# Feed-forward norm factor applied behind the up-projection, in a hybrid decoder layer on eight cores

## The chip, the cores and the metric

The kernel runs on the 8 cores of one Trainium2 chip, all with the same program. Time is device microseconds of the slowest core. Each core has TensorE (PE), VectorE (DVE), ScalarE (ACT), GpSimd (POOL) and SyncE (SP), which issues every DMA of this kernel.

## The reference, cut to what matters

One layer: a token mixer (attention beside a state-space mixer), then a gated feed-forward part with a causal depthwise convolution of width 3. D is 1024, the hidden width D_FF is 2816, everything float32.

```python
def rms_norm(x, gain):
    y = xf * lax.rsqrt(jnp.mean(xf * xf, axis=-1, keepdims=True) + EPS)
    return y * gain

def conv_ffn(h, w_up, conv_w, conv_b, w_down):
    u = causal_dwconv(h @ w_up, conv_w, conv_b)
    g, v = jnp.split(u, 2, axis=-1)
    return (jax.nn.silu(g) * v) @ w_down

    mix = jnp.concatenate([rms_norm(attn, attn_out_norm), ssm], axis=-1) @ w_out
    h = h + rms_norm(mix, norm_mix_post)
    hn = rms_norm(h, norm_ffn_pre)
    h = h + rms_norm(conv_ffn(hn, w_up, conv_w, conv_b, w_down), norm_ffn_post)
```

The factor rsqrt(mean h^2 + EPS) is one number per token. The up-projection is linear, so the factor may be applied to its input or to its result.

## The kernel before, in words

Each core owns 64 tokens and works on a window of 66 (two more for the convolution). The parts that need all 528 tokens it computes for itself; from the output projection on it has only its window. Activations lie transposed: 128 channels on the partitions, tokens along the free axis.

**Weights.** They come as blocks of 128 x 1024 float32 (512 KB), 118 in all, in the order of the list STREAM. SP issues them in that order (`load`, line 401). Each goes to a home, a 4 KB line per partition: 16 in a ring, the others laid over buffers that have been read for the last time (kinds "early", "part", "late", "x", "conv"). `plan()` (line 93) gives every block its home by the place in STREAM at which it becomes free. Before SP issues block i it waits until the home is free, and until block i - QUEUED has landed (line 421), with QUEUED = 3. The "x" homes lie over the split input x_hi and x_lo, which the scores' helpers (kv_tok_hi, kv_tok_lo, probs_t, probs) take over after the last input projection, xs7; before the change all seven are free only after the last latent_out.

**Attention's end and output projection.** PE multiplies 16 blocks out8 to out15 and out0 to out7 into PSUM banks 6 and 7 (`out_block`, line 1581).

**Norm of the mix and the feed-forward norm** (lines 741 to 751, 1147 to 1168, 1644 to 1649). ACT squares bank 6 and bank 7 (the second after DVE's first gain multiply), PE sums the squares with a matrix of ones, ACT makes the factor (Ln, Exp). DVE then makes h1 = mix x gain x factor + x in two halves of 4 channel tiles, h1_gained = h1 x gain of the next norm, ACT squares h1, DVE adds the squares over the tiles (`added`, line 1060), PE sums them with ones, ACT makes the second factor, and DVE multiplies x2 = h1_gained x factor. The up-projection waits for x2.

**Feed-forward part** (lines 1651 to 1700 on PE). There are 11 chunks. Chunk c multiplies four blocks up(4c) to up(4c+3), each two of the eight contraction tiles, into one PSUM bank of four output tiles (two gate, two value). Down blocks of earlier chunks stand between them: the order is up, up, dn(2c-3), up, up, dn(2c-2). After chunk 1 PE turns h1 back to token rows in bank 6 (line 1692), and ACT copies it to h1_own. Behind each chunk ACT does the first tap of the convolution from PSUM (`first_taps`, line 754), DVE the other two taps (`ffn_chunk`, line 1170), ACT the tanh, DVE the gate (`gate`, line 1188), and the result `act` is what the down blocks multiply. The last chunk spreads over two PSUM banks and is done in two halves (`last_tile`, `last_gate`).

**End** (from line 787 on ACT, 1233 on DVE, 1701 on PE): squares of the result, sums, factor, result x gain x factor + h1_own, out.

Of the kernel before, what the change touches and what calls it, by code (L numbers as in the profile page):

```python
# [7 lines left out]
F32R = mybir.dt.float32r  # L8
BF16 = mybir.dt.bfloat16
ALU = mybir.AluOpType  # L10
# [67 lines left out]
       for name in [f"up{4 * c}", f"up{4 * c + 1}"] + [f"dn{2 * c - 3}"] * (c > 1) + [f"up{4 * c + 2}", f"up{4 * c + 3}"]  # L78
       + [f"dn{2 * c - 2}"] * (c > 0)]
# [8 lines left out]
KINDS = (("ring", SLOTS), ("early", 4), ("part", PARTS), ("late", 6), ("x", 7), ("conv", 2))  # L88
HOMES = [(kind, i) for kind, n in KINDS for i in range(n)]
# [3 lines left out]
def plan():  # L93

    free = {h: -1 for h in HOMES}
    for h in HOMES:
# [10 lines left out]
        if kind in ("x", "conv"):  # L107
            free[h] = AT["uv0"] + 0.5 + i / 100
    homes = []
# [8 lines left out]
QUEUED = 3  # L118
# [9 lines left out]
def layer(nc, x_t, x_win, weights, vectors, skip, gains, cos, sin, rope_win, score_mask, y_t):  # L128
    with ExitStack() as ctx:
# [21 lines left out]
        def over(name, shape, start, limit, dt=F32):  # L151
# [90 lines left out]
        h1_g = over("h1_gained", [P, KD, WIN], o_qlat + TB, top[0])  # L242
        h1_own = over("h1_own", [2 * OWN, D // 2], o_qlat, top[0])
# [85 lines left out]
        s_own, s_ownc = sem("h1_turned"), sem("h1_own_ready")  # L329
        s_tap, s_fconv, s_fth, s_actf = (  # L330
            sem(n) for n in ("first_taps", "ffn_conv", "ffn_tanh", "act_ready"))
# [3 lines left out]
        def up_bank(c, t):  # L335

            return UP_BANKS[(c + (t % 2 if c == UPC - 1 else 0)) % 4]
# [62 lines left out]
        def _(sp):  # L400
            def load(i):
# [4 lines left out]
                else:  # L406
# [42 lines left out]
            after_latent = PLAN.index(HOME_AT["x", 0]) + 1  # L449
            for i in range(AT["B1"], after_y):  # L450
                load(i)
# [67 lines left out]
        def _(act):  # L519
# [223 lines left out]
            act.wait_ge(s_mg, 1)  # L743
# [3 lines left out]
            for a in range(2):  # L747
                act.wait_ge(s_h1, a + 1)
# [5 lines left out]
            def first_taps(b):  # L754

                act.wait_ge(*used(f"up{4 * b + 3}"))
# [1055 lines left out]
```

## Time and profile before

| | |
|---|---|
| median of the runs | 285.71 us (285.37 to 287.75) |
| the profiled execution | 285.78 us |
| its span on core 1, the slowest | 284.0 us, mean granted clock 0.930 |
| spans of the other cores | 278.9 to 282.8 us |
| core 4 | 278.9 us, mean granted clock 0.974 |
| core 5 | 280.7 us, mean granted clock 0.978 |
| PE | 253.7 us busy (89%), 3927 matmuls and as many weight loads |
| DVE, ACT | 146.3 us (52%), 89.6 us (32%) |
| read from HBM | 64.41 MB per core |

A span runs from the first to the last instruction of a core. PE's busy time is modelled from pipelined matmuls. The granted clock is the share of TensorE's full speed that the chip allows.

### The profile page before, as it was taken

How to read it: one execution, taken by the hardware profiler on the slowest of the kernel's cores; microseconds unless marked ns; L12 is line 12 of the kernel's file. 1: busy time of each engine (PE TensorE's matmuls, PEld its weight loads, DVE VectorE, ACT ScalarE, POOL GpSimd, SP SyncE). 2: the span in 40 equal slices, each digit the busy share in tenths (PEclk: the TensorE clock that was granted, in tenths of full speed). 3: DMA queues.
4: the chain of work that ended last, by engine and by line, in shares of the span. 5: the costliest groups of instructions: out<-in, count | busy, mean ns of one | idle time of the engine just before them, and what ended most of it. 6: DMA issues, size and time to landing. Idle time of an engine off the chain costs nothing.

```text
span 284.0 us, 8861 instructions; the slowest of 8 cores (278.9 to 284.0 us)
## 1 busy us (share of the span) xinstructions
PE 253.7 (89%) x3927; PEld 235.1 (83%) x3927; DVE 146.3 (52%) x309; ACT 89.6 (32%) x193; POOL 8.7 (3%) x33
## 2 busy tenths in 40 slices
PE   0689999998999989999989999884699999999981
PEld 0589999898999989999977899773689999999960
DVE  1593565697748388476983931304232334433332
ACT  3690630823222133221372421203240332222241
POOL 8102000000000000000000000000000000000000
PEclk9999999997999999999999999999598888888886
DMA  6997898957987723649804648799789888899921
GB/s 145 293 259 222 273 274 290 261 159 234 272 282 237 231 69 128 224 157 284 294 12 148 177 166 289 253 296 286 256 272 318 276 274 307 267 286 277 295 110 37
DMA packets 20419, 65.25 MB, mean 230 GB/s; under 512 B 3411, under 2 KB 3803, under 8 KB 20381
## 3 DMA queue, kind: packets, MB, share of 16 engines
q1 hardware_dynamic: 20381, 64.68, 72.4%
q8 instruction: 31, 0.51, 0.7%
q14 instruction: 7, 0.06, 0.1%
HBM read 64.41 MB, written 0.26 MB: 228 GB/s over the span
## 4 chain that ended last, share of the span: by engine, by line
PE 72%; DVE 13%; ACT 5%; DMA 3%; issue 3%; SPq 1%; DVEq 0%
PE ps L1268 29%; PE ps L1259 8%; PE ps L1260 7%; PE ps L1261 7%; PE ps L1674 7%; DMA x<-x_t_d 3%; PE ps L1249 3%; PE ps L1481 3%; DVE conv L891 2%; DVE weights_lo L812 1%; PE ps L1561 1%; PE ps L1534 1%; DVE q_squares L1060 1%; PE ps L1392 1%; PE ps L1563 1%
## 5 line engine op out<-in xcount | busy, mean ns | idle before, releaser
L1259 PE MATMUL ps<-x_hi,weights_hi 128*128 128x264 f32 (+1 forms) x208 | 64.8, 311 | 10.4 <-DVE weights_lo L812 9.3
L1260 PE MATMUL ps<-x_lo,weights_hi 128*128 128x264 f32 (+1 forms) x208 | 61.7, 297 | 0.0
L1261 PE MATMUL ps<-x_hi,weights_lo 128*128 128x264 f32 (+1 forms) x208 | 61.5, 296 | 0.0
L1268 PEld LDWEIGHTS ps<-x_t,block 128*64 128x64 f32 x1408 | 56.9, 156 | 2.4 <-issue 1.4
L1268 PE MATMUL ps<-x_t,block 128*64 128x66 f32 x1408 | 56.3, 244 | 1.3 <-DVE x_t L1167 1.3
L1259 PEld LDWEIGHTS ps<-x_hi,weights_hi 128*128 128x128 f32 (+1 forms) x208 | 40.8, 196 | 13.3 <-issue 9.4
L1260 PEld LDWEIGHTS ps<-x_lo,weights_hi 128*128 128x128 f32 (+1 forms) x208 | 41.0, 197 | 0.1
L1261 PEld LDWEIGHTS ps<-x_hi,weights_lo 128*128 128x128 f32 (+1 forms) x208 | 40.7, 196 | 0.0
L1674 PE MATMUL ps<-block,act 128*64 128x256 f32 x176 | 30.8, 438 | 1.3 <-DVE act L1223 0.9
L1179 DVE SCALAR_TENSOR_TENSOR ffn_conv<-ps,halved_gate_taps,ffn_conv 128x64 f32<-128x64 f32 x40 | 9.5, 280 | 40.5 <-ACT ffn_conv L766 40.1
L891 DVE SCALAR_TENSOR_TENSOR conv<-xpad,halved_taps,conv 128x528 f32<-128x528 f32 x30 | 23.1, 769 | 1.1
L1674 PEld LDWEIGHTS ps<-block,act 128*64 128x64 f32 x176 | 17.5, 155 | 5.4 <-DVE act L1223 2.0
L766 ACT ACTIVATE ffn_conv<-ps,halved_gate_taps 128x64 f32<-128x64 f32 x22 | 7.8, 401 | 35.2 <-PE ps L1268 35.2
L588 ACT ACTIVATE tanh_conv<-conv 128x528 f32<-128x528 f32 x10 | 6.5, 645 | 36.1 <-DVE conv L891 36.1
L812 DVE TENSOR_TENSOR weights_lo<-block,weights_hi 128x1024 fp32r<-128x1024 f32 (+1 forms) x13 | 15.5, 1189 | 4.0 <-ACT weights_hi L537 3.9
L1268 PE MATMUL ps<-x_window_normed,block 128*64 128x66 f32 (+1 forms) x416 | 13.8, 224 | 0.0
L537 ACT ACTIVATE weights_hi<-block 128x1024 fp32r<-128x1024 f32 (+1 forms) x13 | 13.3, 1024 | 0.9 <-DMA block<-w_kd_d 0.9
L1268 PEld LDWEIGHTS ps<-x_window_normed,block 128*64 128x64 f32 x416 | 12.8, 137 | 1.0 <-issue 0.5
L868 DVE TENSOR_TENSOR xpad<-ps,rstd_b 128x528 f32<-128x528 f32 x10 | 7.0, 702 | 7.7 <-PE ps L1261 7.7
L821 DVE SCALAR_TENSOR_TENSOR x_lo<-x,vec,x_hi 128x528 fp32r<-128x528 f32 x8 | 6.7, 840 | 8.2 <-ACT x_hi L549 8.2
L1268 PE MATMUL ps<-attn_t,block 128*64 128x66 f32 x256 | 7.9, 222 | 2.2 <-issue 2.0
L1268 PEld LDWEIGHTS ps<-attn_t,block 128*64 128x64 f32 x256 | 7.7, 138 | 2.4 <-issue 2.1
(228 smaller groups left out, 350.2 us busy)
## 6 DMA issues: line engine op xcount, KB each, us to landing
block<-w_up_d SPq DMA_DIRECT2D x44, 512.0 KB, 5.4
block<-w_dn_d SPq DMA_DIRECT2D x22, 512.0 KB, 5.4
block<-w_out_d SPq DMA_DIRECT2D x16, 512.0 KB, 5.1
block<-w_xs_d SPq DMA_DIRECT2D x8, 512.0 KB, 5.5
block<-w_z_d SPq DMA_DIRECT2D x8, 512.0 KB, 5.4
x<-x_t_d SPq DMA_DIRECT2D x8, 264.0 KB, 8.4
block<-w_uq_d SPq DMA_DIRECT2D x4, 512.0 KB, 5.5
block<-w_q_d SPq DMA_DIRECT2D x4, 384.0 KB, 9.8
```

Source lines behind the costliest of these rows:

```text
L537: sc.activation(part_of(name)[:, 0:w], block_of(name), ACT.Copy).then_inc(s_hi, 1)
L766: sc.activation(dst[:, i, :], src[:, i * WIN + 2:i * WIN + 2 + OWN], ACT.Identity, scale=w, bias=bias)\
L812: ve.tensor_tensor(lower_of(name), block_of(name), part_of(name)[:, 0:w].bitcast(F32), ALU.subtract).then_inc(s_lo, 1)
L891: ins = ve.scalar_tensor_tensor(cvt, xpad[b][:, t:t + TOK], tap(t), cvt, ALU.mult, ALU.add)
L1179: ins = ve.scalar_tensor_tensor(dst[:, i, :], src[:, i * WIN + t:i * WIN + t + OWN], w, dst[:, i, :], ALU.mult, ALU.add)
L1249: return nc.tensor.transpose(out_ap, in_ap, ident[0:k, 0:k])
L1259: mm(out, hi[:, w], xhi[:, k, c0:c1], start=k == 0, stop=False)
L1260: mm(out, hi[:, w], xlo[:, k, c0:c1], start=False, stop=False)
L1261: ins = mm(out, lo[:, w], xhi[:, k, c0:c1], start=False, stop=k == KD - 1)
L1268: ins = mm(ps[h * OWN:(h + 1) * OWN, bank, c:c + width], w[:, h * OWN:(h + 1) * OWN], rhs, start=start, stop=stop, skip_group_check=True)
L1481: ins = mm(ps[:, 5, 2 * P:4 * P], b_tok[:, t, g * STATE:(g + 1) * STATE], xdte[:, t, :], start=t == 0, stop=t == PAST - 1)
L1674: ins = mm(ps[h * OWN:(h + 1) * OWN, p, 0:c1 - c0], act_t[:, j, :], w[:, h * BANK + c0:h * BANK + c1], start=j == 0, stop=j == KF - 1)
```

## The change

- The factor of the feed-forward norm leaves x2: x2 is now h1 x gain. DVE multiplies each chunk's PSUM bank (4 tiles x 66 tokens) by the factor into an SBUF buffer up_f, and all taps of the convolution read from there.
- h1 and x2 are made in quarters of two channel tiles, and each up block of chunk 0 waits only for its quarter. The sum of h1's squares on PE stands between up1 and up2.
- ACT's second square of the mix waits for the last output block, no longer for DVE; DVE's gain multiplies come each after ACT's square of the same bank.
- The turn of h1 to token rows moves to the end: one half behind the down block 19, one behind the last. DVE reads it from PSUM; the copy h1_own is gone.
- The last chunk uses one bank; its down block 17 moves behind the last up block, in STREAM too.
- In the memory plan kv_tok_lo moves to the end of the x region, so that home x6 is free after xs7, and homes x4 and x5 after the last turn of the probabilities and ssm_t.
- From the first up block on, SP waits for the landing of block i - 4 in place of i - 3.

The diff, cut to its core:

```diff
-       for name in [f"up{4 * c}", f"up{4 * c + 1}"] + [f"dn{2 * c - 3}"] * (c > 1) + [f"up{4 * c + 2}", f"up{4 * c + 3}"]
-       + [f"dn{2 * c - 2}"] * (c > 0)]
+       for name in [f"up{4 * c}", f"up{4 * c + 1}"] + [f"dn{2 * c - 3}"] * (1 < c < UPC - 1)
+       + [f"up{4 * c + 2}", f"up{4 * c + 3}"] + [f"dn{2 * c - 3}"] * (c == UPC - 1) + [f"dn{2 * c - 2}"] * (c > 0)]
...
+X_PROBS, X_FREE = (4, 5), 6
...
+        if h in (("x", i) for i in X_PROBS):
+            free[h] = AT["out10"] + 0.5 + i / 100
+        if h == ("x", X_FREE):
+            free[h] = AT["xs7"] + 0.4
...
-QUEUED = 3
+QUEUED, QUEUED_FFN = 3, 4
...
-        o_probs = o_x + 2 * 4 * KEYT * R_KV
+        o_probs = o_x + 4 * KEYT * R_KV
+        o_short = o_x + X_PROBS[0] * LINE
         kv_tok_hi = over("kv_tok_hi", [P, KEYT, R_KV], o_x, o_probs, F32R)
-        kv_tok_lo = over("kv_tok_lo", [P, KEYT, R_KV], o_x + 4 * KEYT * R_KV, o_probs, F32R)
-        probs_t = over("probs_t", [P, KEYT, ROWS], o_probs, o_part, F32R)
-        probs = [over(f"probs_{i}", [RW, TOK], o_probs + (5 + i) * TB, o_part) for i in range(2)]
-        assert o_probs + 7 * TB <= o_x + 7 * LINE
-        xs_d = over("xs_skipped", [P, XT, WIN], o_x + 7 * LINE + 64, o_part)
+        kv_tok_lo = over("kv_tok_lo", [P, KEYT, R_KV], o_x + 7 * LINE, o_part, F32R)
...
+        up_f = [over(f"up_factored_{i}", [P, 4, WIN], o, o_qlat) for i, o in enumerate((o_at + 1024, o_kvhi + TB))]
...
-                    if kind in ("x", "conv"):
+                    if kind == "x" and n_home == X_FREE:
+                        sp.wait_ge(*used("xs7"))
+                    elif kind == "x" and n_home in X_PROBS:
+                        sp.wait_ge(s_T, RT)
+                        sp.wait_ge(s_ssm, 1)
+                    elif kind in ("x", "conv"):
...
-                    sp.wait_ge(*landed(STREAM[i - QUEUED][0]))
+                    sp.wait_ge(*landed(STREAM[i - (QUEUED if i < FFN else QUEUED_FFN)][0]))
...
-            act.wait_ge(s_mg, 1)
+            act.wait_ge(*used("out7"))
...
-                act.wait_ge(s_h1, a + 1)
+                act.wait_ge(s_h1, 2 * a + 2)
...
-                act.wait_ge(*used(f"up{4 * b + 3}"))
+                act.wait_ge(s_upf, b + 1)
...
+            for c in range(UPC - 1):
                 first_taps(c)
-                if c == 2:
-                    act.wait_ge(s_own, 1)
-                    sc.activation(h1_own[:, :], ps[:, 6, :], ACT.Copy).then_inc(s_ownc, 1)
+                act.wait_ge(s_fconv, c + 1)
+                sc.activation(th[c % 2][:, :, :], cv[c % 2][:, 0:2, :], ACT.Tanh).then_inc(s_fth, 1)
+            first_taps(UPC - 1)
...
-            gained(half_of(mix_g, 1), bank_of(1), gain_c, 4).then_inc(s_mg, 1)
-            dve.wait_ge(s_nsq, 3)
-            gained(half_of(mix_g, 0), bank_of(0), gain_c, 0).then_inc(s_mg, 1)
+            for a in range(2):
+                dve.wait_ge(s_nsq, 3 + a)
+                gained(half_of(mix_g, a), bank_of(a), gain_c, 4 * a).then_inc(s_mg, 1)
             dve.wait_ge(s_rn, 3)
             dve.wait_ge(s_mg, 2)
             dve.wait_ge(s_xw, 16)
-            for a in range(2):
-                step(ve.tensor_tensor(half_of(h1, a), half_of(mix_g, a), over_t(factor[:, WIN:2 * WIN], 4), ALU.mult))
+            def quarter_of(ap, i):
+                return ap[:, 2 * i:2 * i + 2, :]
+
+            for i in range(4):
+                step(ve.tensor_tensor(quarter_of(h1, i), quarter_of(mix_g, i), over_t(factor[:, WIN:2 * WIN], 2), ALU.mult))
                 done()
-                ve.tensor_tensor(half_of(h1, a), half_of(h1, a), half_of(x_own, a), ALU.add).then_inc(s_h1, 1)
-            dve.wait_ge(s_h1, 2)
-            for a in range(2):
-                step(gained(half_of(h1_g, a), half_of(h1, a), vec[:, V_FF:V_FF + KD], 4 * a))
+                ve.tensor_tensor(quarter_of(h1, i), quarter_of(h1, i), quarter_of(x_own, i), ALU.add).then_inc(s_h1, 1)
+                dve.wait_ge(s_h1, i + 1)
+                gained(quarter_of(x2, i), quarter_of(h1, i), vec[:, V_FF:V_FF + KD], 2 * i).then_inc(s_x2, 1)
             dve.wait_ge(s_nsq, 6)
             added(h1_sq[:, :, :], red[:, 0:WIN]).then_inc(s_red, 1)
             dve.wait_ge(s_rn, 4)
-            done()
-            for a in range(2):
-                ve.tensor_tensor(half_of(x2, a), half_of(h1_g, a), over_t(factor[:, 0:WIN], 4), ALU.mult)\
-                    .then_inc(s_x2, 1)
+
+            def with_factor(b):
+
+                dve.wait_ge(*used(f"up{4 * b + 3}"))
+                if b >= 2:
+                    dve.wait_ge(s_fconv, b - 1)
+                ve.tensor_tensor(up_f[b % 2][:, :, :], ps[:, UP_BANKS[b % 4], 0:4 * WIN].rearrange("p (t q) -> p t q", q=WIN),
+                                 over_t(factor[:, 0:WIN], 4), ALU.mult).then_inc(s_upf, 1)
...
-            dve.wait_ge(s_ownc, 1)
+            dve.wait_ge(s_own, 2)
...
-            pe.wait_ge(s_red, 3)
-            halves(1, 0, WIN, ones, red[:, 0:WIN], True, True).then_inc(s_nss, 1)
...
-                    pe.wait_ge(s_fconv, c - 3 + (c == UPC - 1))
+                    pe.wait_ge(s_upf, c - 3)
...
-                    if c == 0 and i % 2 == 0:
-                        pe.wait_ge(s_x2, i // 2 + 1)
+                    if c == 0:
+                        pe.wait_ge(s_x2, i + 1)
...
+                if c == 0:
+                    pe.wait_ge(s_red, 3)
+                    halves(1, 0, WIN, ones, red[:, 0:WIN], True, True).then_inc(s_nss, 1)
+                if 1 < c < UPC - 1:
                     down_block(2 * c - 3)
                 up(c, (2, 3))
+                if c == UPC - 1:
+                    down_block(2 * c - 3)
                 if c > 0:
                     down_block(2 * c - 2)
-                if c == 1:
-                    for a in range(2):
-                        for t in range(4):
-                            ins = mm(ps[a * OWN:(a + 1) * OWN, 6, t * P:(t + 1) * P], h1[:, 4 * a + t, HALO:WIN],
-                                     ident[:, :], start=True, stop=True)
-                    ins.then_inc(s_own, 1)
+            def own_rows(a):
+                for t in range(4):
+                    ins = mm(ps[a * OWN:(a + 1) * OWN, 6, t * P:(t + 1) * P], h1[:, 4 * a + t, HALO:WIN],
+                             ident[:, :], start=True, stop=True)
+                ins.then_inc(s_own, 1)
+
             down_block(KF - 3)
+            own_rows(0)
             pe.wait_ge(s_actf, UPC)
             down(KF - 2, (0, 1)).then_inc(s_used, 1)
             pe.wait_ge(s_actf, UPC + 1)
             down(KF - 1, (0,)).then_inc(s_down, 1)
             down(KF - 1, (1,)).then_inc(s_used, 1)
+            own_rows(1)
```

## Rows read from the trace of the kernel before

**Rows 1.** Timeline of core 1, from the mix's norm to the first up block; start us, us, engine.

```profile
194.51 0.39 ACT L744 ACTIVATE mix_squares<-ps 128x264 f32<-128x264 f32 x1 [0.61 <-DVE mix_gained L1126]
...
196.33 0.43 DVE L1156 TENSOR_TENSOR h<-mix_gained,norm_factors 128x264 f32<-128x264 f32 x1 [1.51 <-ACT norm_factors L543]
196.80 0.43 DVE L1158 TENSOR_TENSOR h<-h,x_window 128x264 f32<-128x264 f32 x1
197.15 0.43 DVE L1156 TENSOR_TENSOR h<-mix_gained,norm_factors 128x264 f32<-128x264 f32 x1
...
198.08 0.42 ACT L749 ACTIVATE attn_squares<-h 128x264 f32<-128x264 f32 x1 [0.39 <-DVE h L1158]
...
198.77 1.09 DVE L1060 TENSOR_REDUCE q_squares<-attn_squares 128x66 f32<-128x528 f32 x1
...
199.92 0.49 PE L1268 MATMUL ps<-q_squares,ones 128*64 128x66 f32 x4 [4.27 <-DVE q_squares L1060]
...
201.68 9.65 PE L1268 MATMUL ps<-x_t,block 128*64 128x66 f32 x256 [1.27 <-DVE x_t L1167]
```

**Rows 2.** Chain of waits of core 1, feed-forward part; start us, us, what.

```profile
201.68 5.85 PE ps L1268 x128
...
211.68 1.28 PE ps L1674 x8
212.95 1.22 PE ps L1692 x13
...
217.67 2.13 PE ps L1268 x60
...
220.91 2.13 PE ps L1268 x60
```

**Rows 3.** Windows of core 1, PE: stretch, us, PE busy, clock, DMA share, GB/s.

```profile
198.90:202.30 3.40, 1.11 (x16) 0.50 0.72 222
```

**Rows 4.** Timeline of core 1 at the end.

```profile
271.85 0.41 ACT L766 ACTIVATE ffn_conv<-ps,halved_gate_taps 128x64 f32<-128x64 f32 x1 [3.05 <-PE ps L1268]
...
274.43 1.28 PE L1674 MATMUL ps<-block,act 128*64 128x256 f32 x8 [0.52 <-DVE act L1223]
...
276.13 1.28 PE L1674 MATMUL ps<-block,act 128*64 128x256 f32 x8 [0.42 <-DVE act L1223]
...
277.99 0.69 PE L1703 MATMUL ps<-stat,same_token 128*128 128x1 f32 x4 [0.57 <-ACT junk L789]
```

**Rows 5.** Core 1's weight DMAs on SP's timeline, their landing (240 to 270), and windows.

```profile
168.89 1.26 SPq L422 DMA_DIRECT2D block<-w_up_d  x2
...
262.20 5.78 SPq L422 DMA_DIRECT2D block<-w_dn_d  x4
...
DMA to landing us min/median/max: 4.4/5.3/7.0
...
125.00:135.00 10.00, 10.00 (x128) 9.55 (x127) 6.47 (x10) 1.56 (x4) 0.00 (x0) 1.00 0.91 308
...
225.00:265.00 40.00, 40.00 (x904) 37.91 (x902) 13.81 (x60) 9.61 (x30) 0.00 (x0) 0.81 0.90 286
```

**Rows 6.** Code: page's instruction queue; PE's waits on cores 1, 4, 5; core 4's timeline.

```profile
q8 instruction: 31, 0.51, 0.7%
...
PE ps L1268 <- issue: 2.0, 1, 2.0
...
PE ps L1268 <- issue: 5.3, 7, 1.3
...
PE ps L1674 <- DMA block<-w_dn_d: 2.5, 3, 1.5
...
243.49 0.34 PE L1268 MATMUL ps<-x_t,block 128*64 128x66 f32 x5 [0.76 <-issue]
...
249.99 0.86 PE L1268 MATMUL ps<-x_t,block 128*64 128x66 f32 x21 [1.28 <-issue]
```

More of the change, by code:

```diff
@@ L208, in layer @@
         dt_b = over("dt_b", [SH, TOK], o_tr + 7 * TB, top[0])
-        o_probs = o_x + 2 * 4 * KEYT * R_KV
+        o_probs = o_x + 4 * KEYT * R_KV
+        o_short = o_x + X_PROBS[0] * LINE
         kv_tok_hi = over("kv_tok_hi", [P, KEYT, R_KV], o_x, o_probs, F32R)
-        kv_tok_lo = over("kv_tok_lo", [P, KEYT, R_KV], o_x + 4 * KEYT * R_KV, o_probs, F32R)
-        probs_t = over("probs_t", [P, KEYT, ROWS], o_probs, o_part, F32R)
-        probs = [over(f"probs_{i}", [RW, TOK], o_probs + (5 + i) * TB, o_part) for i in range(2)]
-        assert o_probs + 7 * TB <= o_x + 7 * LINE
-        xs_d = over("xs_skipped", [P, XT, WIN], o_x + 7 * LINE + 64, o_part)
+        kv_tok_lo = over("kv_tok_lo", [P, KEYT, R_KV], o_x + 7 * LINE, o_part, F32R)
+        probs_t = over("probs_t", [P, KEYT, ROWS], o_probs, o_short, F32R)
+        xs_d = over("xs_skipped", [P, XT, WIN], o_short, o_part)
+        probs = [over(f"probs_{i}", [RW, TOK], o_short + (1 + i) * TB, o_part) for i in range(2)]
+        assert o_probs + 4 * KEYT * ROWS <= o_short and 3 * TB <= 2 * LINE
         o_at = top[0]
@@ L449, in _ @@
             after_latent = PLAN.index(HOME_AT["x", 0]) + 1
+            assert after_y < after_latent
             for i in range(AT["B1"], after_y):
@@ L764, in first_taps @@
                                 vec[:, V_FB + KF + j:V_FB + KF + j + 1]))
-                    src = ps[:, up_bank(b, i), :]
-                    sc.activation(dst[:, i, :], src[:, i * WIN + 2:i * WIN + 2 + OWN], ACT.Identity, scale=w, bias=bias)\
+                    sc.activation(dst[:, i, :], src[:, i, 2:2 + OWN], ACT.Identity, scale=w, bias=bias)\
                         .then_inc(s_tap, 1)
-            for c in range(UPC):
-                if c:
-                    b = c - 1
-                    act.wait_ge(s_fconv, b + 1)
-                    if b >= 2:
-                        act.wait_ge(s_actf, b - 1)
-                    sc.activation(th[b % 2][:, :, :], cv[b % 2][:, 0:2, :], ACT.Tanh).then_inc(s_fth, 1)
+            for c in range(UPC - 1):
                 first_taps(c)
-                if c == 2:
-                    act.wait_ge(s_own, 1)
-                    sc.activation(h1_own[:, :], ps[:, 6, :], ACT.Copy).then_inc(s_ownc, 1)
+                act.wait_ge(s_fconv, c + 1)
+                sc.activation(th[c % 2][:, :, :], cv[c % 2][:, 0:2, :], ACT.Tanh).then_inc(s_fth, 1)
+            first_taps(UPC - 1)
             for i in range(2):
@@ L782, in _ @@
                 act.wait_ge(s_fconv, UPC + i)
-                act.wait_ge(s_actf, b - 1)
                 sc.activation(th[b % 2][:, i, :], cv[b % 2][:, i, :], ACT.Tanh).then_inc(s_fth, 1)
@@ L1225, in _ @@
             for c in range(UPC - 1):
+                with_factor(c)
                 ffn_chunk(c)
                 gate(c)
+            with_factor(UPC - 1)
             last_tile(0)
@@ L1663, in up @@
                             c0 = kk * BANK + t * P
-                            ins = halves(up_bank(c, t), t * WIN, WIN, w[:, c0:c0 + P], x2[:, 2 * i + kk, :],
-                                         i == 0 and kk == 0 and t <= (c == UPC - 1), i == 3 and kk == 1)
+                            ins = halves(UP_BANKS[c % 4], t * WIN, WIN, w[:, c0:c0 + P], x2[:, 2 * i + kk, :],
+                                         i == 0 and kk == 0 and t == 0, i == 3 and kk == 1)
                     ins.then_inc(s_used, 1)
```

23 lines of the change are left out of this document (9 added, 14 removed).

## Prediction

> **What bounds the kernel now.** I read the page first: PE is busy 89% of the span, DMA engines about as much in the last third. Then the chain of waits, which says what PE stood still for. In the feed-forward part (from 201.68 on core 1, the slowest) the chain is PE alone: two up blocks and one down block every 220.91 - 217.67 = 3.24 us, so 1.08 us a block [rows 2]. PE waits for no weight there. Ahead of it lies the one large hole: after the squares of the mix PE has nothing until 199.92 (4.27 idle), does 0.49 us of sums, and idles 1.27 more until the normed x2 is there [rows 1]. In that hole, behind the 4.27 us of idling, the granted clock fell from 1.00 (2.4 GHz) to 0.50, the 1.2 GHz level [rows 3], and so the first four up blocks (x128) took 5.85 us, 1.46 each [rows 2]; the next four, the rest of the 9.65 us of x256, took 3.80, 0.95 each [rows 1, 2]. At the end PE waits twice for act, 0.52 and 0.42 [rows 4].
>
> Second I asked how near the other two supplies are. **Weights:** from 168.89 on the queue always holds three blocks and is the only limit on loading; 54 blocks are left there (12 of 66 were issued before). The last is issued at 267.7 (262.20 + 5.78 is its end) and lands 5.3 later, at 273.0; 53 intervals in 98.8 us make 1.86 us a block [rows 5]. It is used at 276.13 [rows 4], so the margin is 3 us. Core 5, at full clock, has none: it waits 2.5 us for down blocks [rows 6]. **Code:** 31 packets, together 0.51 MB, on the instruction queue are 16 KB each; 3927 weight loads plus 3927 matmuls over 31 make 253 instructions a packet [rows 6]. PE's "issue" stops are these packets being late: 2.0 us once on core 1 (at 190.36, amid the attention rows' output blocks), 7 stops and 5.3 us on core 4, whose clock stays at 1.0 [rows 6]. At 1.08 us a block (32 matmuls, 32 loads; a down block 8 and 8) one packet lasts 256/144 x 3.24 = 5.8 us; on core 1 that was just enough all the way, since no stop is listed after 192.3.
>
> **The change, part by part** (core 1; span times).
>
> *Squares of the mix.* The second square no longer waits for VectorE's gain multiply; it starts at 194.51 after that [rows 1], and could at 194.05. The ones matmuls then are next in line behind the first sixteen: 0.3 us sooner. Factor ready at 196.03 instead of 196.33.
>
> *h1 in quarters, x2 without the factor.* A half took 0.43 us; a dependent instruction starts 0.47 after the one before, an independent one 0.35 after [rows 1]. A quarter has 132 instead of 264 elements, 0.14 us less: 0.29 long, 0.33 and 0.21 apart. A quarter's three (multiply, add, gain) take 0.33 + 0.33 + 0.29 = 0.95, and the next starts 0.87 after it. So the first x2 is there at 196.98 and up0 starts at 197.05, where it started at 201.68.
>
> *The sums inside chunk 0.* This takes part of it back. PE does up0 and up1 (0.95 each at full clock) by 199.0 and then stands at the squares' sum, put before up2. VectorE has its fourth quarter done at 196.03 + 3 x 0.87 + 0.95 = 199.6, ScalarE's second square (0.42) ends at 199.8, the reduce takes 1.09: 200.9. Sums 0.49, then up2 and up3: 203.3. Before, chunk 0 ended at 201.68 + 5.85 = 207.53. **Gain 4.2 us**, of which about half is the clock: no stretch without PE work is longer than 1.9 us now.
>
> *Factor behind the up-projection.* Eleven VectorE instructions of 264 elements from PSUM, 0.44 us each, 4.8 us on an engine that is busy 13.81 of 40 us there [rows 5]; hidden in ten chunks. Per chunk it adds 0.44 plus a handover to the chain taps, tanh, gate. In chunk 0 that chain shows: from 207.53 to the first down block at 211.68 it took 4.15 [rows 2], now 4.65, so from 203.3 to 207.95; up4 to up7 cover it only to 207.1. PE's gap there grows from 0.3 to 0.85. At dn0 the shift is 211.68 - 207.95 = 3.7 us. In later chunks the chain (4.65) has five blocks (5.4) before it is asked for. The taps read SBUF instead of PSUM; I take nothing for it, bound by +0.1 us in a chain of eight (0.8), which later chunks hide.
>
> *Own rows last.* The 1.22 us of transposes after dn0 leave the path [rows 2]: shift 3.7 + 1.2 = 4.9 us when up8 starts. ScalarE's copy goes too; it held nobody.
>
> *End.* dn17 moves behind up43. From up43's end (just before the taps at 271.85) dn20 came 2.6 later and dn21 4.3 later [rows 4]; with the factor 3.1 and 4.8. PE now has three down blocks (3.2) and half of the own rows (0.6) first, then dn20 to 4.9, so both waits (0.94) vanish; in: 0.6 of own rows before dn20, and the second 0.6 ahead of the last sums, where 0.57 idle [rows 4] takes nearly all. Two down blocks run packed at 1.08 instead of 1.28: 0.2. **Net 0.4 us.** Sum on PE's path: 4.9 + 0.4 = 5.3 us.
>
> *Homes and queue.* One home (x6) opens after xs7; one block more is loaded in the loading gap before 168.9, so 53 remain. The other two open after the last turn of probabilities (about 171.3). SP waits for that at up13, with every later load behind it; but with three or four blocks under way from 168.9 on, up13's turn comes no sooner, so it costs nothing. If the rate stayed at 1.86, the last weight would land at 273.0 - 1.9 = 271.1; PE wants it at 276.13 - 5.3 = 270.8: cost 0.3. In 225 to 265 the queues moved 286 GB/s at share 0.90, in 125 to 135 308 [rows 5]; at 308 a block of 0.524 MB takes 1.70 us, and 52 of them after a first landing at 168.9 + 5.3 end at 263. So weights are no limit, cost 0 to 0.3. The price of the fourth block is its effect on code. If the engines carry at most about 308 GB/s, four blocks take 4 x 1.70 = 6.8 us each to land instead of 5.3. A code packet that waits behind them may come later by up to the same 1.5 us. Nearest rows: core 1's one stop of 2.0 and core 4's seven, 0.8 in the mean and 1.3 at most, all with three under way [rows 6]. Lower bound 0. Upper bound: every packet 6.8 instead of 5.8 apart, 1.0 x 9 packets until loading ends at 263, plus 1.5 at the stop near 190: 10.5 us. I take 1.0: mostly the known stop at 190 growing, as core 1's packets have had slack at the 0.81 clock.
>
> The Trainium skill, in "Runtime: NRT & Kernel Launch", section "Instruction fetch mechanics", says that code streams in blocks of 16 KiB and that crossing one is mostly hidden. The size agrees with [rows 6]; the hiding doesn't, at 2.0 and 5.3 us of stops. By "DMA: Bandwidth & Descriptors", section "Queues, rings and completion order", each engine takes the rows of queues in turn, a packet each, so a deeper weight queue would leave code fetches alone: by that the sum ends 1.0 us lower, and the rival of late code falls away.
>
> **Sum.** Profiled execution 285.78 (span 284.0 plus 1.8 around it), 0.1 from the runs' median of 285.71. 285.78 - 5.3 + 1.0 = 281.5; the 0.3 of weights isn't added, as the rate should rise. Forecast **281.4 us**.
>
> **Rivals.**
> *Late code* (fourth block): half to nearly all of the packets in the feed-forward part stop PE by 0.3 to 0.9 us. For it: core 4 takes 249.99 - 243.49 = 6.5 us from one packet's first matmul to the next one's, 1.28 of it waiting [rows 6], so a trip can be longer than core 1's 5.8. Against: core 1 never stopped in 80 us. 9 packets x 0.5 plus 1.2: 285.78 - 5.3 + 5.7 = 286.2; from 283 to 288.5.
> *Slower*: the same mechanism at its bound, trips locked behind four blocks on all cores: 285.78 - 5.3 + 10.5 = 291. It decides at a trip of about 6.7 us (then 0.9 x 9 gives the gain back); above that the change loses.
> *Clock*: PE still works in pieces from 195.7 to 201.4, with two pauses of 1.4 and 1.9 us in place of one of 4.27. If the clock falls all the same, up2 and up3 take 1.46 each: 1.0 us, and 0.5 more where a longer code stop at 190 does the same to the output blocks: 283.0.
> *Change does nothing for the end*: the load rate stays at 1.86 or sinks (all eight cores draw on the same memory), as core 5 shows. Then the end follows the weights: last landing 271.1 to 273, end 7.9 later plus 1.8: 281 to 282.7. Mostly inside the forecast.
> *More gain*: the queue's code effect nil, the clock full longer before it settles at 0.81: 279.8.
>
> **Chances.** Forecast case 0.46 (280 to 282.8); more gain 0.06; clock or weights above 282.8 0.12; late code 0.27; lock 0.09. The range 279.8 to 286.8 leaves out the upper third of late code and the lock, and a little below. One per cent, 2.9 us, is about what a measurement here tells from no change: faster by over 1% (under 282.9) 0.56; within 0.35; slower 0.09.
>
> **What would show it.** Right: up0 starts 0.7 to 1.1 us after the mix factor; a PE wait of about 2 us for the reduce before up2; no 0.50 clock in the first chunk; up8 about 5 us sooner; no act wait at the end; loading ends near 263 and DMA share nears 1.0 from 170 on; own rows after dn19 and dn21. Wrong: "issue" stops of PE after 210 on cores at 0.81, each about 0.5 us or more (code); PE waits for down blocks from DMA (weights); last landing still at 271 or later; a first chunk at 1.46 us a block.

## The result, and the profile after

The changed kernel takes 291.01 us in the median (290.38 to 292.74), against 285.95 for the kernel before in the same comparison: ratio 1.0195, with a 95% interval of 1.015 to 1.0239. The ratio is taken over the executions in which neither half of the chip ran slow, so it isn't quite the quotient of the two medians. The change makes the kernel 5 us slower, where 4 us faster was forecast. The profiled execution took 290.69 us. Its slowest core is again core 1, with a span of 289.0 us (before 284.0).

The first lines to read are on the page: engines, queues and the costliest groups of the changed kernel (busy us and share; mean ns of one; idle before it and its releaser).

```profile
span 289.0 us, 8876 instructions; the slowest of 8 cores (279.1 to 289.0 us)
...
PE 245.7 (85%) x3927; PEld 228.9 (79%) x3927; DVE 150.8 (52%) x324; ACT 90.8 (31%) x192; POOL 8.0 (3%) x33
...
q8 instruction: 31, 0.51, 0.7%
...
L1275 PE MATMUL ps<-x_t,block 128*64 128x66 f32 x1408 | 49.1, 226 | 15.5 <-issue 13.6
...
L1172 DVE TENSOR_TENSOR up_factored<-ps,norm_factors 128x264 f32<-128x264 f32 x11 | 4.8, 432 | 27.0 <-PE ps L1275 27.0
...
block<-w_up_d SPq DMA_DIRECT2D x44, 512.0 KB, 6.7
```

The new factor step costs what was said (eleven times 432 ns, 4.8 us). The same 31 code packets are fetched. But the up-projection's matmuls now have 13.6 us of "issue" ahead of them, and a weight block takes 6.7 us to land. What PE of core 1 stood still for from 185 us on (us in total, times, longest):

```profile
PE ps L1275 <- issue: 17.3, 9, 3.2
PE ps L1275 <- DVE q_squares L1059: 1.3, 1, 1.3
PE ps L1679 <- issue: 1.0, 1, 1.0
PE ps L1679 <- DVE act L1228: 0.6, 1, 0.6
```

That is 18.3 us of "issue" in ten stops, where [rows 6] had one stop of 2.0, and no wait for weights. That these stops are late code is shown further down. The chain of waits shows where they fall (start, us, what):

```profile
185.28 1.31 issue
...
190.49 2.35 issue
...
205.83 3.25 issue
209.08 2.73 PE ps L1275 x85
...
212.67 0.99 PE ps L1275 x32
...
232.34 2.95 issue
...
236.00 1.81 PE ps L1679 x8
...
239.79 0.92 PE ps L1679 x8
...
247.10 2.56 issue
...
259.26 2.09 issue
261.35 0.39 PE ps L1275 x6
...
263.24 2.86 PE ps L1275 x62
...
272.48 3.69 PE ps L1275 x126
```

The windows of core 1 (stretch, us, PE, PEld, DVE, ACT, POOL busy, clock, DMA share, GB/s) show loading under way in the first two rows and over in the last:

```profile
198.00:208.00 10.00, 5.81 (x174) 5.42 (x174) 5.69 (x20) 4.14 (x9) 0.00 (x0) 1.00 1.00 312
208.00:218.00 10.00, 7.31 (x199) 7.18 (x201) 3.73 (x15) 2.05 (x6) 0.00 (x0) 1.00 1.01 327
...
268.00:278.00 10.00, 10.00 (x258) 9.78 (x254) 5.88 (x24) 3.41 (x11) 0.00 (x0) 1.00 0.01 3
```

While four blocks are under way the DMA engines are full at 312 to 327 GB/s and PE is busy 5.8 and 7.3 of 10 us. When no weight is in flight PE is busy all the time, at the same clock. The clock is 1.00 in these rows, where before it was 0.81 in 225 to 265 [rows 5]. So beside its stops PE had a faster clock. It was not full all the way: behind the stops of 2.95 and 2.09 us the granted clock was 0.50 for some 3 us, and a down block took 1.81 us instead of 0.92, two up blocks 2.86 instead of 1.82. Behind the stops of 3.25 and 2.56 us it stayed at 1.00.

The first chunk, on which most of the forecast gain stood, and the end (timeline of core 1; start, us, engine):

```profile
197.47 0.30 DVE L1158 TENSOR_TENSOR h<-mix_gained,norm_factors 128x132 f32<-128x132 f32 x1 [1.54 <-ACT norm_factors L550]
...
198.58 2.44 PE L1275 MATMUL ps<-x_t,block 128*64 128x66 f32 x64 [1.78 <-DVE x_t L1125]
...
201.19 1.10 DVE L1059 TENSOR_REDUCE q_squares<-attn_squares 128x66 f32<-128x528 f32 x1 [0.16 <-ACT attn_squares L756]
...
202.35 0.34 PE L1275 MATMUL ps<-q_squares,ones 128*64 128x66 f32 x4 [1.33 <-DVE q_squares L1059]
...
247.80 6.85 SPq L428 DMA_DIRECT2D block<-w_dn_d  x5
...
281.13 1.08 PE L1679 MATMUL ps<-block,act 128*64 128x256 f32 x8 [0.63 <-DVE act L1228]
...
283.02 0.61 PE L1715 MATMUL ps<-stat,same_token 128*128 128x1 f32 x4
```

up0 starts 1.11 us after the factor step, as forecast; a reduce wait of 1.33 follows; no 0.50 clock falls in this chunk. The rearrangement of the chunk worked. Where the time went: up8 starts at 212.67 instead of 214.17 [rows 2], 1.5 us sooner, though 3.25 us of code stop in chunk 0 and 1.7 more at 185 to 193 (1.31 + 2.35 against 2.0 [rows 6]) lie ahead of it. From up8 to the last sums (283.02) it then takes 70.35 us, where it took 277.99 - 214.17 = 63.82 [rows 2, 4]: 6.5 more. 6.5 - 1.5 = 5.0 is the difference of the two spans.

### The profile page after: what moved, and what is told of

It reads as the page before. It is cut to its first block, busy times and chain, and to the rows that moved or that the text cites. A ratio compares the mean times of both kernels' runs of the same rounds, so it can differ in the third digit from the quotient of the medians.

```text
span 289.0 us, 8876 instructions; the slowest of 8 cores (279.1 to 289.0 us)
## 1 busy us (share of the span) xinstructions
PE 245.7 (85%) x3927; PEld 228.9 (79%) x3927; DVE 150.8 (52%) x324; ACT 90.8 (31%) x192; POOL 8.0 (3%) x33
## 4 chain that ended last, share of the span: by engine, by line
PE 69%; DVE 12%; issue 9%; ACT 4%; DMA 3%; SPq 1%; DVEq 0%
PE ps L1275 27%; PE ps L1266 8%; PE ps L1267 7%; PE ps L1268 7%; PE ps L1679 6%; DMA x<-x_t_d 3%; PE ps L1256 3%; PE ps L1488 2%; DVE conv L890 2%; DVE weights_lo L811 1%; PE ps L1568 1%; PE ps L1541 1%; DVE q_squares L1059 1%; PE ps L1399 1%; PE ps L1570 1%
## 5 line engine op out<-in xcount | busy, mean ns | idle before, releaser
L1266 PE MATMUL ps<-x_hi,weights_hi 128*128 128x264 f32 (+1 forms) x208 | 63.8, 307 | 10.8 <-DVE weights_lo L811 10.0
L1275 PEld LDWEIGHTS ps<-x_t,block 128*64 128x64 f32 x1408 | 48.8, 142 | 19.1 <-issue 18.3
L1275 PE MATMUL ps<-x_t,block 128*64 128x66 f32 x1408 | 49.1, 226 | 15.5 <-issue 13.6
L1268 PE MATMUL ps<-x_hi,weights_lo 128*128 128x264 f32 (+1 forms) x208 | 60.6, 291 | 0.0
L1679 PE MATMUL ps<-block,act 128*64 128x256 f32 x176 | 25.4, 399 | 1.7 <-issue 1.0
L772 ACT ACTIVATE ffn_conv<-up_factored,halved_gate_taps 128x64 f32<-128x64 f32 x22 | 8.6, 433 | 36.2 <-DVE up_factored L1172 36.2
L1172 DVE TENSOR_TENSOR up_factored<-ps,norm_factors 128x264 f32<-128x264 f32 x11 | 4.8, 432 | 27.0 <-PE ps L1275 27.0
L1184 DVE SCALAR_TENSOR_TENSOR ffn_conv<-up_factored,halved_gate_taps,ffn_conv 128x64 f32<-128x64 f32 x40 | 9.6, 282 | 15.4 <-ACT ffn_conv L772 15.0
L1679 PEld LDWEIGHTS ps<-block,act 128*64 128x64 f32 x176 | 15.1, 143 | 2.4 <-DVE act L1228 1.1
L1275 PE MATMUL ps<-attn_t,block 128*64 128x66 f32 x256 | 8.8, 230 | 3.9 <-issue 3.7
## 6 DMA issues: line engine op xcount, KB each, us to landing
block<-w_q_d SPq DMA_DIRECT2D x4, 384.0 KB, 10.5
```

The costliest lines, as they stand in the source:

```text
L772: sc.activation(dst[:, i, :], src[:, i, 2:2 + OWN], ACT.Identity, scale=w, bias=bias)\
L1184: ins = ve.scalar_tensor_tensor(dst[:, i, :], src[:, i, t:t + OWN], w, dst[:, i, :], ALU.mult, ALU.add)
L1266: mm(out, hi[:, w], xhi[:, k, c0:c1], start=k == 0, stop=False)
L1268: ins = mm(out, lo[:, w], xhi[:, k, c0:c1], start=False, stop=k == KD - 1)
L1275: ins = mm(ps[h * OWN:(h + 1) * OWN, bank, c:c + width], w[:, h * OWN:(h + 1) * OWN], rhs, start=start, stop=stop, skip_group_check=True)
L1679: ins = mm(ps[h * OWN:(h + 1) * OWN, p, 0:c1 - c0], act_t[:, j, :], w[:, h * BANK + c0:h * BANK + c1], start=j == 0, stop=j == KF - 1)
```

## The experiments

Theory A: the fourth weight block makes code packets late (my "late code" and "slower" rivals), and the rest of the change gains. Theory B: the stops come from the rest, because a PE that runs ahead and at full clock asks for code sooner, and the fourth block is innocent. Further rivals: the end follows the last weight, or the load rate, or the full DMA engines slow PE by some way other than code. In every diff the line of the queue is the one by which SP waits for block i - 3 or i - 4.

**The two halves apart.** First the changed kernel with three blocks.

```diff
-QUEUED, QUEUED_FFN = 3, 4
+QUEUED, QUEUED_FFN = 3, 3
```

> The changed kernel with one part undone: SP again waits for block i - 3 all the way. Theory A (late code: four weight blocks under way make each 16 KB packet of PE's instructions arrive 6 to 7.5 us after the one before is begun, and PE stands still at each): PE's 'issue' stops behind the up-projection's start fall from 17 us on core 1 to under 3 us, a packet again comes in 3 to 5 us, and the time falls from 291.0 to 281 (280 to 282.5). Rival B (the new feed-forward chain itself, the factor and the taps from SBUF, slows PE): 290 to 291, stops as before. Rival C (the three homes that open sooner bring load and so the stops): within 1 us of 291 too, since the homes stay.

Then the kernel before, with nothing but the fourth block.

```diff
-QUEUED = 3
+QUEUED, QUEUED_FFN = 3, 4
...
-                    sp.wait_ge(*landed(STREAM[i - QUEUED][0]))
+                    sp.wait_ge(*landed(STREAM[i - (QUEUED if i < FFN else QUEUED_FFN)][0]))
```

> The kernel before with one part of the change alone: from the first up block on SP waits for block i - 4 instead of i - 3. A: 'issue' stops of PE of 10 to 17 us in the feed-forward part, DMA share near 1.0, last weight landed by 260, and slower than before: 291 to 295 against 286. B: 285 to 286.5, no stops after 210. If four under way did nothing but load faster, the time would stay at 286, since PE waited for no weight on the slowest core.

Measured, beside 282.25 us (281.62 to 283.97) of the kernel before in that comparison: three blocks 281.89 (280.26 to 282.62), a difference within the spread of either; the kernel before with a fourth block 291.35 (289.6 to 291.62), ratio 1.0306, interval 1.0259 to 1.0354. The waits of its slowest core, core 5, from 205 on, and its window:

```profile
PE ps L1268 <- issue: 11.6, 8, 2.3
PE ps L1674 <- DVE act L1223: 1.5, 2, 0.9
...
205.00:250.00 45.00, 36.57 (x915) 34.28 (x912) 13.82 (x60) 10.09 (x31) 0.00 (x0) 0.96 1.00 322
```

The old code, in its old order, with one more block under way, stops eight times for code, at DMA share 1.00 and 322 GB/s. So do the other seven cores: from 205 on each of the eight stops for 8.7 to 11.6 us in all, and none waits for a weight. So the price belongs to the block, and B falls: 0.0306 x 282.25 = 8.6 us (7.3 to 10.0). The gain of the rest stays open. In the three-block kernel the slowest core, core 3 (span 280.7), stands out in its windows:

```profile
205.00:210.00 5.00, 5.00 (x89) 5.00 (x91) 0.42 (x3) 0.00 (x0) 0.00 (x0) 0.50 1.00 318
210.00:260.00 50.00, 50.00 (x1099) 50.00 (x1097) 21.73 (x87) 14.05 (x40) 0.00 (x0) 0.81 0.86 275
```

Here one code stop of 2.97 us fell at 201.85, amid chunk 1; the clock was then 0.50 for five us (1.2 GHz) and 0.81 after it. It waited for no weight from 205 on. Cores 2 and 3, the two at 0.93 in the mean, were the slowest; the six nearer to 1.00 end 3 to 7 us sooner.

**Half as many instructions.** If code is what stops PE, fewer instructions should cure it. The up matmuls take their weights 128 columns wide, instead of two halves of 64: 16 in a block instead of 32. The same edit was run with four and with three blocks.

```diff
-                            ins = halves(UP_BANKS[c % 4], t * WIN, WIN, w[:, c0:c0 + P], x2[:, 2 * i + kk, :],
-                                         i == 0 and kk == 0 and t == 0, i == 3 and kk == 1)
+                            ins = mm(ps[:, UP_BANKS[c % 4], t * WIN:(t + 1) * WIN], w[:, c0:c0 + P], x2[:, 2 * i + kk, :],
+                                     start=i == 0 and kk == 0 and t == 0, stop=i == 3 and kk == 1, skip_group_check=True)
```

> The changed kernel, four blocks under way, with the up-projection's matmuls 128 columns of weights wide in place of two of 64: a chunk's four up blocks have half as many PE instructions (128 instead of 256). A: three blocks (two up, one down) need 80 instructions instead of 144, so a packet of 256 lasts about 10 us at the old pace and covers a trip of 6 to 7.5 us: stops in the feed-forward part fall under 3 us (those amid the output blocks before it stay), time 281 to 284 if a wide matmul takes no longer than its two halves. Rival D (contention for memory or its ports at DMA share 1.0, not code, stops PE): stops stay at 10 us or more, 288 to 291.

> The wide up-projection with three blocks under way. It prices the wide matmul where code isn't late: against the run with halves and three under way, the same time within 1 us if a block costs PE 1.08 us at clock 0.81 either way; up to 8 us slower if a wide weight load isn't hidden under the matmul before it. A: no 'issue' stop in the feed-forward part. Estimate 280.5.

Measured: 402.29 us (ratio 1.4248, 1.4176 to 1.4319) and 397.86 (1.4069, 1.4 to 1.4139), where 281 to 284 and 280.5 were expected. As a test of code it says nothing, since PE itself became the bound. For the three-block one, the windows and the matmul groups of core 1, then of core 2:

```profile
220.00:260.00 40.00, 40.00 (x183) 34.83 (x184) 5.53 (x22) 3.51 (x10) 0.00 (x0) 0.50 0.73 235
...
L1669 PE MATMUL ps<-x_t,block 128*128 128x66 f32 x149 | 33.1, 423 | 0.0
...
220.00:260.00 40.00, 40.00 (x341) 35.22 (x341) 12.32 (x50) 7.79 (x23) 0.00 (x0) 1.00 0.91 289
...
L1669 PE MATMUL ps<-x_t,block 128*128 128x66 f32 x277 | 32.9, 277 | 0.0
```

Even at clock 1.00 a wide matmul takes 32.9 / 277 = 0.119 us, sixteen of them 1.9 us, against 0.92 for a block in halves (3.69 for the four of the row at 272.48, above). And core 1, like six others, sat at 0.50 in this stretch. Why was not found out.

**The same pair again, and single parts.** The changed kernel, unaltered, and the three-block version once more; then the three-block version with parts of the change taken away or made lighter.

> The changed kernel as it is, beside the runs with three under way, so that both are compared with the kernel before on one chip. Theory A (a fourth block under way makes PE's code late; the rest of the change gains something): slower than before by 1.5 to 2.5%, and slower than the same kernel with three under way by 2 to 3%. Rival E (chips differ, and the change is neutral where no core runs at clock 0.81): within 1% of before.

> The changed kernel with QUEUED_FFN back at 3, once more beside the others: its earlier ratio to before was 0.999. A, now sharpened: at full clock both this kernel and the one before are held by code packets of 5 to 6 us and by the last weight, so 4 to 5 us won at the start of the feed-forward part come back as only 0 to 2: ratio 0.990 to 1.000. If the gain were whole, 0.981.

Beside 284.8 us of the kernel before: 288.7 (ratio 1.0151, 1.0102 to 1.0201) with four blocks, 281.26 (0.9897, 0.9852 to 0.9942) with three. By the ratio the rest of the change is worth 2.9 us here (1.7 to 4.2), where the first comparison showed 0.4, and inside the changed kernel the fourth block costs 288.7 - 281.26 = 7.4. Four blocks, core 6, from 205 on:

```profile
PE ps L1275 <- issue: 13.1, 8, 3.2
...
205.00:255.00 50.00, 39.41 (x932) 37.28 (x934) 18.91 (x76) 10.85 (x32) 0.00 (x0) 0.93 0.98 324
```

Three blocks, core 7, its slowest: waits from 185 on, window, and timeline at the end.

```profile
PE ps L1275 <- issue: 5.5, 4, 2.2
PE ps L1275 <- DMA block<-w_up_d: 2.6, 2, 1.8
PE ps L1679 <- DMA block<-w_dn_d: 2.1, 3, 1.4
...
205.00:255.00 50.00, 45.52 (x1178) 41.49 (x1176) 23.87 (x96) 14.27 (x41) 0.00 (x0) 1.00 0.88 267
...
259.47 8.40 SPq L428 DMA_DIRECT2D block<-w_dn_d  x5
...
266.36 4.50 PE L1679 MATMUL ps<-block,act 128*64 128x256 f32 x24 [1.44 <-DMA block<-w_dn_d]
...
273.42 1.08 PE L1679 MATMUL ps<-block,act 128*64 128x256 f32 x8 [0.17 <-DMA block<-w_dn_d]
```

PE does a quarter more in the same 50 us (1178 matmuls instead of 932). What holds it now is both supplies: 5.5 us of code, 4.7 of weights. The other seven cores wait 3.2 to 12.0 us for code and 0 to 5.6 for weights. On this core the last weight is issued at 267.5 (259.47 + 8.40, less the 0.3 of the issue itself), as on core 1 before the change [rows 5], and the last down block waits for it.

Homes opened as late as before the change (storage layout kept, three blocks under way):

```diff
-        if h in (("x", i) for i in X_PROBS):
-            free[h] = AT["out10"] + 0.5 + i / 100
-        if h == ("x", X_FREE):
-            free[h] = AT["xs7"] + 0.4
...
-                    if kind == "x" and n_home == X_FREE:
-                        sp.wait_ge(*used("xs7"))
-                    elif kind == "x" and n_home in X_PROBS:
-                        sp.wait_ge(s_T, RT)
-                        sp.wait_ge(s_ssm, 1)
-                    elif kind in ("x", "conv"):
+                    if kind in ("x", "conv"):
```

> The changed kernel with three under way and without the three homes that open sooner: the memory layout stays, but all x homes wait for the last latent_out again. It prices the homes. If the end of the feed-forward part hangs on the last weight's landing, one block fewer in the gap before 169 us costs 1.0 to 1.9 us against after_q3_again; if it hangs on code alone, 0 to 0.5 us.

283.17 us, ratio 0.9953 (0.9914 to 0.9991): by the two ratios 1.6 us of the 2.9 come from the earlier homes. The intervals overlap, and the last weight was issued no sooner in the one profile than in the other (at 261.6 to 267.6 and at 261.2 to 268.0 over the cores), so this is a direction at most. Neither its size nor its cause is shown.

Down blocks 512 columns wide, half as many matmuls in each but the last, at the price that squares and y wait for the last block as a whole (the edit of ACT and DVE left out):

```diff
...
-                for p in pieces:
-                    c0, c1 = PIECES[p]
+                for c0, c1 in ([(0, BANK)] if len(pieces) == 2 else [PIECES[p] for p in pieces]):
                     for h in range(2):
-                        ins = mm(ps[h * OWN:(h + 1) * OWN, p, 0:c1 - c0], act_t[:, j, :],
-                                 w[:, h * BANK + c0:h * BANK + c1], start=j == 0, stop=j == KF - 1)
+                        ins = mm(ps[h * OWN:(h + 1) * OWN, 0, c0:c1], act_t[:, j, :],
+                                 w[:, h * BANK + c0:h * BANK + c1], start=j == 0, stop=j == KF - 1,
+                                 skip_group_check=True)
```

> Three under way, and each down block but the last in matmuls of 512 result columns in place of two of 256: the same products with 8 instead of 16 PE instructions, so three blocks need 136 instead of 144. The end is some 0.9 us longer, since both squares wait for the last down block (they now share one bank). A (code packets pace PE at full clock): a packet covers 6% more work, 11 packets of 5.6 us become 10.4: up to 3.4 us off, 0.9 back, so 1 to 2.5 us faster than after_q3_again. If PE's own work or the weights pace it: 0 to 1 us slower.

282.12 us, ratio 0.9909 (0.9869 to 0.9948): no gain beside 0.9897. That fits an end set by the last weight and not by code.

**Depth as the dial.** Two, four at first and then three, and the lighter down blocks with four.

```diff
-QUEUED, QUEUED_FFN = 3, 4
+QUEUED, QUEUED_FFN = 3, 2
```

> The changed kernel with only two weight blocks under way from the first up block on, for the dose: A (a code packet waits behind the weight blocks under way): a packet's trip falls to 2.5 to 4 us (5 to 5.5 with three, 6.5 with four), PE's 'issue' stops in the feed-forward part to under 1 us, while loading slows to 2.1 to 2.4 us a block and PE waits for blocks from DMA by 10 us or more: 287 to 300 us. Rival C (code packets are slow by themselves when PE runs at full clock): stops as with three, 5 us or more.

306.42 us in one execution, more than the 287 to 300 expected. Waits of its slowest core, core 2, from 205 on, and the window:

```profile
PE ps L1275 <- DMA block<-w_up_d: 14.1, 15, 2.1
PE ps L1679 <- DMA block<-w_dn_d: 9.6, 8, 1.9
PE ps L1275 <- issue: 0.6, 2, 0.5
...
205.00:245.00 40.00, 34.13 (x854) 31.61 (x850) 17.15 (x68) 10.49 (x31) 0.00 (x0) 1.00 0.70 218
```

The code stops are all but gone, at 0.6 us, as on the other cores (0 to 0.8), and the price is paid in weights: 23.7 us.

```diff
-                    sp.wait_ge(*landed(STREAM[i - (QUEUED if i < FFN else QUEUED_FFN)][0]))
+                    sp.wait_ge(*landed(STREAM[i - (QUEUED_FFN if FFN <= i < FFN + 22 else QUEUED)][0]))
```

> The changed kernel with four under way only for the first 22 feed-forward blocks (those issued up to about 182 us), then three. If both limits are as I now read them (weights end the slowest core with three under way, code with four): the stream runs 1 to 2 us ahead of the one with three, and the stops in the feed-forward part stay at 4 to 8 us: ratio to before 0.982 to 0.990, against 0.990 with three all the way. If the stop amid the output blocks grows by as much as loading wins, 0.990.

280.0 us, ratio 0.9877 (0.9801 to 0.9953): faster than the kernel before and the changed one, and not told apart from three throughout (0.9897). Waits of its slowest core, core 4 (span 278.0), from 185 on:

```profile
PE ps L1275 <- issue: 11.3, 12, 2.4
...
PE ps L1679 <- issue: 0.5, 1, 0.5
PE ps L1679 <- DMA block<-w_dn_d: 0.3, 1, 0.3
```

Beside the slowest core with three blocks it saves weights (0.3 instead of 4.7) and pays in code (11.8 instead of 5.5). The mean of the eight cores from 185 on says the same more mildly: weights 0.7 instead of 3.0, code 8.9 instead of 7.0. One wait is traded for the other.

The lighter down blocks (the diff above, with `QUEUED_FFN` at 4):

> Four under way and the down blocks in matmuls of 512 columns (136 PE instructions for three blocks instead of 144; 0.9 us longer at the end). With four, no core waits for a weight, so code should pace PE alone: about 10 packets of 6.5 us cover 6% more work each, 3.9 us off, 0.9 back: ratio to before 1.005 to 1.010, where the changed kernel has 1.015 to 1.0195. If the stops aren't code: 1.018 to 1.023, slower by the 0.9.

286.77 us, ratio 1.0101 (1.0 to 1.0201), against 1.0151 and 1.0195 for the changed kernel. By the medians the direction is that of code as the pace-maker (fewer instructions, fewer packets). But the intervals overlap, so the time alone doesn't prove A. The places of the stops do, as the next part shows.

Last, the sums of the h1 squares put after up3 instead of before up2, to see if the 1.3 us wait in chunk 0 is worth anything:

```diff
                 up(c, (0, 1))
-                if c == 0:
-                    pe.wait_ge(s_red, 3)
-                    halves(1, 0, WIN, ones, red[:, 0:WIN], True, True).then_inc(s_nss, 1)
                 if 1 < c < UPC - 1:
                     down_block(2 * c - 3)
                 up(c, (2, 3))
+                if c == 0:
+                    pe.wait_ge(s_red, 3)
+                    halves(1, 0, WIN, ones, red[:, 0:WIN], True, True).then_inc(s_nss, 1)
```

> Three under way, and the sum of h1's squares on PE behind up3 instead of between up1 and up2, so that PE's 1.7 us wait for VectorE's reduce inside chunk 0 goes. If PE's own order set the end: 1.5 us faster than the same kernel with the sum in between (0.990 of before, so 0.985). If the last weight or the code sets it: no difference, 0.988 to 0.992, PE's waits for DMA or code longer by what the wait gave.

281.23 us, ratio 0.9923 (0.9885 to 0.9962): the time stays, beside 0.9897 with the wait. So with three blocks the wait inside chunk 0 isn't what sets the end.

**Are the stops code?** The traces settle it. With the changed kernel the eight cores have 65 "issue" stops of PE of 0.15 us or more from 205 on, and every one ends 1.0 to 1.6 us after a packet of the instruction queue has ended. In the kernel before with four blocks it is 64 of 65. And counted by weight loads from the start of the program, the stops stand at the same places on every core, 129 or 130 loads (some 256 PE instructions) apart: 2429, 2558, 2687, 2816, 2945, 3074, 3203, 3333. In the four-block kernel with the lighter down blocks they stand at the same counts, give or take one, though the same count is reached in a later block there. A wait for memory or for a port would follow the work; these stops follow the count of instructions.

**The trip of a code packet.** From the packets' ends and these places I worked out how long a packet takes: its end less the time at which PE passed the crossing before, plus 1.35 us, the time from a late packet's end to PE's next work. The range is that of the cores' means, in the loading part from 205 on, with landing and rate of some of these cores beside it:

```
blocks under way        2           3, clock 0.81   3, clock 1.00   4
packet's trip, mean us  3.4 to 4.1  3.9 to 4.3      4.8 to 5.6      5.7 to 6.7
block's landing, us     4.5 to 4.9  5.4 to 5.6      5.4 to 5.6      6.4 to 6.5
GB/s                    218         285 to 288      269 to 284      319 to 322
```

A packet lasts PE 5.9 us at the 0.81 clock and 4.9 at 1.00 (crossing to crossing: core 1 before the change, and core 1 of the changed kernel after loading). With four blocks under way most packets are late at either clock; with three, some are, at full clock; with two, almost none. The trip grows with a block's own landing. That the packet stands in line behind the weights is the reading that fits; the traces show when it starts and ends, not what it waits for. The Trainium skill, in "DMA: Bandwidth & Descriptors", section "Queues, rings and completion order", describes each engine as taking the queues' rows in turn, by which a deeper weight queue would leave code alone; the trips disagree with what I drew from it.

## Why the prediction was wrong

Step by step, on core 1:

- *Squares of the mix, quarters, x2 without the factor*: held. The factor step came at 197.47 instead of 196.03, as the output blocks ahead of it had stopped 1.7 us more for code and the clock was at 0.50 for some 3 us behind that stop (the 0.5 us of the clock rival); from it up0 came 1.11 later (forecast 197.05 - 196.03 = 1.02), and x2 every 0.87 us as said.
- *Sums inside chunk 0*: held. Reduce at 201.19, 3.72 after the factor step (forecast 3.8), wait 1.33 where 1.9 was forecast, because PE was late itself. The clock rival fell in this chunk: 1.00 from 198 to 208.
- *Factor behind the up-projection*: held. PE waits for no chunk's act but the last one's; in chunk 0 the code stop of 3.25 us covered what was forecast to show.
- *Own rows last, and the end*: held in sum, though PE was now at full clock. Sums of the end start 6.73 us after up43; before it was 6.14, with one down block (1.08) less behind up43, so the gain is 6.14 + 1.08 - 6.73 = 0.5 (forecast 0.4). But an act wait of 0.63 remained, as a PE at full clock is through its three blocks sooner.
- *Homes and queue*: the rate rose as said, the last block was issued at 254.3 (247.80 + 6.85, less 0.3) and landed at about 261 (forecast 263), and with four blocks nothing waits for weights. The homes were costed at 0 to 0.3 lost; with three blocks the medians point the other way, to a gain of 1.6 that isn't clear of the noise.
- *The price of the fourth block* is **the step that failed**. The text bounds it by 0 and 10.5 and takes 1.0, "mostly the known stop at 190 growing, as core 1's packets have had slack at the 0.81 clock". Measured: 8.6 us (7.3 to 10.0) in the kernel before, 7.4 in the changed one. The mechanism was named, and the measured time is that of its bound, the rival *Slower* (291), which had a chance of 0.09. The size was mis-set by the choice of the near end, and the change lost where it was to gain.

What was wrong in that choice can be read in the rows. One: full DMA engines made the block's landing 1.3 us longer (5.4 to 6.7; 1.5 was the bound), and core 1's code trip grew by more than that, from 3.9 to 6.4. It had slack at three blocks, and with four it had none even against the 5.9 us that a packet lasts at 0.81. From 209.08 to 261.35 PE passes eight packets, 6.53 each instead of 5.8: 5.9 us. Two: the stop at 190 became 1.7 longer, and chunk 0, which had none, got one of 3.25. Three: the clock gives and takes. From 261.35 to 266.10, two up blocks, a down block and six matmuls took 4.75 us, about 1.3 more than at 0.81; the 14 blocks after it took 0.91 each instead of 1.08, 2.4 less. 5.9 + 1.7 + 3.25 + 1.3 - 2.4 = 9.8, and 285.78 - 5.3 + 9.8 = 290.3, beside the measured 290.69. This is a sum on one core of one execution, in which stops can cover other waits; the price of the block alone is the 8.6 of the experiment. Nor was core 1's slack a cover for the other cores: core 4, at full clock in the same profile, already stopped seven times [rows 6].

The point from which it decides, "a trip of about 6.7 us", is a slip of the prediction's own sum: 9 packets x 0.9 is 8.1, not the 5.3 of gain. By its terms the gain is used up at 5.8 + 5.3 / 9 = 6.4 us, or at 6.3 with the 1.2 of the stop near 190. The measured trips lie at that point, and the gain was smaller than the 5.3: 2.9 in the second comparison and 0.4 in the first. *Change does nothing for the end* comes nearest for that part, in time (281 to 282.7; measured 281.26 and 281.89) and on the slowest core of the second comparison, whose last weight is issued at 267.5 as before. In the first the slowest core was held by its clock of 0.81 and waited for no weight, so there the time agrees by luck. That the eight cores draw on the same memory, the rival's reason, no run shows. The 5.3 us were a sum on PE's path alone; whether that path became so much shorter no run shows, as code, weights or the clock held it in all of them.

By the Trainium skill, "Runtime: NRT & Kernel Launch", section "Instruction fetch mechanics", a crossing is mostly hidden; here 18.3 us of one core's span weren't.

## What to carry to other kernels

Before one more transfer is put in flight, look for what else travels on the same engines. Where a long unrolled kernel fetches code while it streams weights, "issue" stops in the profile can be that code being late (here 65 of 65), and the depth of the weight queue is a dial between two waits: here, from 205 on, 23 to 27 us of weights on each core at two, up to 7.5 us of code and 5.6 of weights at three, 7.5 to 16 us of code at four. When a cost is bounded from both sides and the mechanism is already seen on some cores, price it by those cores and not by the one that happens to be slowest.

## What the runs showed of the hardware that was not expected

A code packet's trip followed the number of 512 KB blocks under way (3.4 to 4.1, 3.9 to 5.6, 5.7 to 6.7 us), though all the code is 0.7% of the queues' time. Whether bytes in flight or the number of transfers does it wasn't tried.

In two profiles with three blocks a core's stops and its clock go together. In 225 to 265 of the kernel before, the six cores at 0.81 have PE busy for all of 40 us, and the two at 1.00, cores 4 and 5, stop for code. In 210 to 260 of the three-block kernel it is the same: cores 2 and 3 at 0.81 without a stop, the six at 1.00 with PE busy 45.3 to 46.4 of 50 us. Whether the stops bring the full clock or the full clock the stops isn't shown. Core 1 of the changed kernel also kept 1.00 through 268 to 278 without a stop. In the first of them cores of one half of the chip, 4 and 5 at 1.00 beside 6 and 7 at 0.81, were at different clocks at the same time. The medians of the kernel before went from 282.25 to 285.95 between comparisons; two of them, 282.25 and 284.8, are of the same chip. Why they differ stays open.

The float32 matmul with 128 weight columns and 66 moving ones costs 1.9 us a block against 0.92 in two halves at the same clock. While core 2 kept 1.00, the seven others were at 0.50 with PE busy for all of 40 us. What decides between them stays open.
